# Attention on two sets of three PSUM banks, with wider exponentials and one bank for the context sums

## What was changed

- The scores go to two sets of three banks, 0-2 and 3-5, in turn (`scores_in`). A step takes up to three key tiles, so one exponential reads up to 1536 columns. The triangle of a block is one step of 1280 columns. A head has 13 steps (1, 3, 4 and 5 for the four blocks).
- Scores are always issued two steps ahead, behind the exponential that frees their set.
- All blocks put their context sums in bank 7, so the first `pv` of a block waits for signal `"n"` of the block before (it was the block before that).
- The side jobs stand behind other steps, among them the last steps of blocks.
- Query and probability buffers are three each, at other places.
- VectorE's `out` (one operation) takes the scan's chunks 12 to 15 from PSUM; ScalarE did it with three operations each. `values(15)` uses bank 4 and is issued before the first scores. The second step's scores wait for `yv_ok` of chunk 13.

```diff
         def steps_of(bi):
             qb = blocks[bi][1]
-            full = [(bi, [(kt, 0, 0), (kt + 1, 0, 512)], 1024) for kt in range(0, 4 * qb, 2)]
+            full = []
+            for k, n in ((), ((0, 2), (2, 2)), ((0, 3), (3, 3), (6, 2)), ((0, 3), (3, 3), (6, 3), (9, 3)))[qb]:
+                full.append((bi, [(k + j, 0, 512 * j) for j in range(n)], 512 * n))
             k = 4 * qb
-            return full + [(bi, [(k, 0, 0), (k + 1, 128, 512)], 896), (bi, [(k + 2, 256, 0), (k + 3, 384, 256)], 384)]
+            return full + [(bi, [(k, 0, 0), (k + 1, 128, 512), (k + 2, 256, 1024), (k + 3, 384, 896)], 1280)]
...
         def scores_in(p):
-            return 7 * 512 if p in small else wide.index(p) % 2 * 1024
+            return p % 2 * 1536
...
         def side_at(bi, i):
...
-            s = (0, 2, 6, 12)[qb] + i
+            s = (0, 1, 4, 8)[qb] + i
+            x = {0: ("q", 4 * h + 2), 2: ("q", 4 * h + 3), 5: ("q", 4 * h + 4), 6: ("k", h + 1, 0), 8: ("k", h + 1, 1),
+                 9: ("q", 4 * h + 5), 11: ("k", h + 1, 2), 12: ("k", h + 1, 3)}.get(s)
+            if h % 2 == 0 and s in (1, 3):
+                x = ("t", 4 * h - 2 + s // 2)
+            if h % 2 == 1 and s in (3, 7):
+                x = ("t", 4 * h + s // 4)
...
# TensorE, attention
-                    if place[p] == 0 and bi >= 2:
-                        on.wait_ge(*yc_ok.at(l, bi - 2, "n"))
+                    if place[p] == 0 and bi >= 1:
+                        on.wait_ge(*yc_ok.at(l, bi - 1, "n"))
...
-                            ins = pe.matmul(ps[4 + bi % 2][:, t * 66:t * 66 + 65], lhsT=PT(p)[:, c:c + 128], rhs=VA(kt, h),
+                            ins = pe.matmul(ps[7][:, t * 66:t * 66 + 65], lhsT=PT(p)[:, c:c + 128], rhs=VA(kt, h),
...
                 for p in range(len(P)):
                     on.wait_ge(*p_act.at(l, p))
-                    for n in range(p, len(P)):
-                        if issued_at[n] == p:
-                            scores_qk(l, n)
-                    if p >= 1:
-                        pv(p)
+                    if p + 2 < len(P):
+                        scores_qk(l, p + 2)
+                    pv(p)
                     for x in side_at(P[p][0], place[p]):
...
# who takes the scan's chunks out of PSUM
-        by_vector = (1, 3, 5, 7, 9, 11)
+        by_vector = (1, 3, 5, 7, 9, 11, 12, 13, 14, 15)
...
# TensorE, end of the scan
+                values(15)
                 on.wait_ge(*dl_ok.at(l, 15))
+                on.wait_ge(*v_act.at(l, 14))
                 scores_qk(l, 0)
-                on.wait_ge(*y_dve.at(l, 15, "S"))
-                scores_qk(l, 1)
-                values(15)
                 turn1(l, 13)
                 turn1(l, 14)
+                on.wait_ge(*yv_ok.at(l, 13))
+                on.wait_ge(*v_act.at(l, 15))
+                scores_qk(l, 1)
+                turn1(l, 15)
```

More of the change, by code:

```diff
@@ L175, in build @@
         MC2["rec"] = ring[0][:, 3968:3976].bitcast(F32)
-        MC2["PT2"] = ring[0][:, 2048:3072]
+        MC2["Q2"] = layout(("Q", BF16, 512), off=11264)["Q"]
         D1a = layout(("w", BF16, S_LEN), off=MC2["@ytok"] + 1024)["w"]
@@ L269, in scaled @@
             if n < 31:
-                o = 7168 + (n - 25) // 2 * 4096 + (n - 25) % 2 * 384
+                o = (3072, 11264, 3840)[(n - 25) // 2] + (n - 25) % 2 * 384
                 return xn[:, o:o + 384]
@@ L281, in sz, with sz_at @@
         def sz(i):
-            o = (i // 4) * 4096 + (i % 4) * 768
+            o = sz_at(i // 4) + (i % 4) * 768
             return xn[:, o:o + 768].bitcast(F32)
+        def sz_at(qb):
+            return qb * 4096 + (1024 if qb % 2 else 0)
         def QT(bi):
-            o = (bi // 2 % 2) * 4096 + 3072 + (bi % 2) * 512
-            return xn[:, o:o + 512]
+            return MC2["Q2"] if bi % 3 == 2 else xn[:, 4608 + bi % 3 * 8192:5120 + bi % 3 * 8192]
         def ytok(qb, t):
@@ L297, in szs @@
         def szs(qb):
-            return xn[:, qb * 4096:qb * 4096 + 3072].bitcast(F32).rearrange("p (t e) -> p t e", e=384)
+            return xn[:, sz_at(qb):sz_at(qb) + 3072].bitcast(F32).rearrange("p (t e) -> p t e", e=384)
         def PT(p):
[L301 to L304, removed]
+            return ring[0][:, 2048:3584] if p % 3 == 2 else xn[:, 3072 + p % 3 * 8192:4608 + p % 3 * 8192]
         def KT(l, h):
@@ L326, in turn_bank @@
         def turn_bank(c):
-            return 3 if c < 14 else (6, 5)[c - 14]
-        by_vector = (1, 3, 5, 7, 9, 11)
+            return 3 if c < 14 else (6, 7)[c - 14]
+        by_vector = (1, 3, 5, 7, 9, 11, 12, 13, 14, 15)
         def values_at(c):
@@ L371, in side_at @@
             h, qb = blocks[bi]
-            s = (0, 2, 6, 12)[qb] + i
[L373 to L381, removed]
+            s = (0, 1, 4, 8)[qb] + i
[5 more added lines that the diff above has]
+                x = ("t", 4 * h + s // 4)
+            if h == 5 and s == 11:
+                x = ("t", 22)
             if x is None or (x[0] == "k" and x[1] > 5) or (x[0] != "k" and not 0 <= x[1] < len(blocks)):
@@ L571, in values @@
                 def values(kt):
-                    on.wait_ge(*(v_act.at(l, kt - 1) if kt > 10 else cz_act.at(l, 15)))
-                    pe.matmul(ps[2][:, 0:384], lhsT=kvn[:, kt * 128:(kt + 1) * 128], rhs=wkv[:, :], start=True,
+                    on.wait_ge(*(mt_ok.at(l, 15) if kt == 15 else v_act.at(l, kt - 1) if kt > 10 else cz_act.at(l, 15)))
+                    pe.matmul(ps[4 if kt == 15 else 2][:, 0:384], lhsT=kvn[:, kt * 128:(kt + 1) * 128], rhs=wkv[:, :], start=True,
                               stop=True).then_inc(*v_mm.did(l, kt))
@@ L669, in side_free @@
                 if n == 6:
-                    on.wait_ge(*yb_ok.at(l, 14))
+                    on.wait_ge(*yv_ok.at(l, 14))
             def prep(l, x):
@@ L691, in scores_qk @@
                     on.wait_ge(*prep_ok.at(l, "q", bi))
-                on.wait_ge(*prep_ok.at(l, "k", h, parts[0][0] // 4))
+                on.wait_ge(*prep_ok.at(l, "k", h, max(kt for kt, q0, c0 in parts) // 4))
                 for kt, q0, c0 in parts:
@@ L705, in pv @@
                     h, qb = blocks[bi]
-                    if place[p] == 0 and bi >= 2:
-                        on.wait_ge(*yc_ok.at(l, bi - 2, "n"))
+                    if place[p] == 0 and bi >= 1:
+                        on.wait_ge(*yc_ok.at(l, bi - 1, "n"))
                     if p == 0:
                         on.wait_ge(*v_one.at(l))
-                    if p == 2:
-                        on.wait_ge(*yb_ok.at(l, 15))
-                    for kt, q0, c0 in parts:
+                        on.wait_ge(*yv_ok.at(l, 15))
+                    for kt, q0, c0 in sorted(parts):
                         for t in range(q0 // 128, 4):
                             c = c0 + t * 128 - q0
-                            ins = pe.matmul(ps[4 + bi % 2][:, t * 66:t * 66 + 65], lhsT=PT(p)[:, c:c + 128], rhs=VA(kt, h),
+                            ins = pe.matmul(ps[7][:, t * 66:t * 66 + 65], lhsT=PT(p)[:, c:c + 128], rhs=VA(kt, h),
                                             start=kt == 0 and t == 0, stop=kt == 4 * qb + t, skip_group_check=True)
@@ L720, in attention @@
                     on.wait_ge(*p_act.at(l, p))
-                    if p == 0:
-                        pv(p)
-                        on.wait_ge(*yb_ok.at(l, 13))
-                        on.wait_ge(*v_act.at(l, 15))
-                    for n in range(p, len(P)):
-                        if issued_at[n] == p:
-                            scores_qk(l, n)
-                    if p >= 1:
-                        pv(p)
+                    if p + 2 < len(P):
+                        scores_qk(l, p + 2)
+                    pv(p)
                     for x in side_at(P[p][0], place[p]):
@@ L734, in attention @@
                             prep(l, x)
-                    if p == 0:
-                        turn1(l, 15)
             def turn(l, bi):
@@ L752, in out_proj @@
                         i = tb * 8 + dc
-                        if i in (4, 5):
-                            on.wait_ge(*yc_ok.at(l, 18 + i, "n"))
                         if i >= 6:
@@ L884, in probs @@
                 on.wait_ge(*qk_mm.at(l, p))
-                if p >= 3 and issued_at[p] < p - 2:
-                    on.wait_ge(*pv_mm.at(l, p - 3))
                 act.activation(out=PT(p)[:, 0:w], in_=psa[:, scores_in(p):scores_in(p) + w], func=AF.Exp,
@@ L895, in ssd @@
             def ssd(l):
-                for c in range(19):
+                for c in range(18):
                     k = c - 1
@@ L920, in ssd @@
                         act.activation(out=V(kt).rearrange("p (h e) -> p h e", e=66)[:, :, 0:64],
-                                       in_=ps[2][:, 0:384].rearrange("p (h e) -> p h e", e=64), func=AF.Copy).then_inc(*v_act.did(l, kt))
+                                       in_=ps[4 if kt == 15 else 2][:, 0:384].rearrange("p (h e) -> p h e", e=64),
```

(18 more changed lines are left out.)

## The computation

```python
# end of branch B (6 heads of 64, scan in chunks of 128 tokens)
g = (y * jax.nn.silu(s_z)).reshape(b, s, SSD_GROUPS, D_SSD // SSD_GROUPS)
y_b = rmsnorm(g, norm_g.reshape(SSD_GROUPS, D_SSD // SSD_GROUPS), SSD_NORM_EPS)
# branch C (6 heads, keys of 64 + 32, values of 64)
sc = (einsum('bqhd,bkhd->bhqk', qn, k_nope) + einsum('bqhr,bkr->bhqk', qr, k_rope)) * scale
pr = softmax(where(kpos <= qpos, sc, -inf))
y_c = einsum('bhqk,bkhd->bqhd', pr, v) * silu(c_z)
# then
x = x + concatenate([y_a, y_b, y_c]) @ w_out
```

## Baseline

| what | value |
|---|---|
| median of 3 runs | 892.15 us (890.76 to 893.15) |
| profiled execution, its own time | 893.0 us |
| its span on the slowest core | 891.3 us (cores 886.9 to 891.3) |
| TensorE matmul busy | 799.5 us, 90% |
| ScalarE busy | 578.0 us, 65% |
| VectorE busy | 572.4 us, 64% |
| GpSimd busy | 241.3 us, 27% |
| exponentials of attention (line 887) | 160 in 138.4 us and 80 in 71.5 us |
| first and last exponential | 292.4 and 821.0 us |
| chain that ended last, by engine | TensorE 70%, VectorE 8%, ScalarE 8%, issue 6% |

### Its profile

How to read it: one execution, slowest core, us unless ns; L and a number is a source line. 1 busy time by engine, 2 the same in 40 slices (tenths; PEclk the granted TensorE clock), 3 DMA queues, 4 the chain that set the end, 5 groups by cost and what they waited for, 6 DMA issues and landing times.

```text
span 891.3 us, 17259 instructions; the slowest of 8 cores (886.9 to 891.3 us)
## 1 busy us (share of the span) xinstructions
PE 799.5 (90%) x5682; PEld 431.4 (48%) x5682; DVE 572.4 (64%) x896; ACT 578.0 (65%) x1047; POOL 241.3 (27%) x265
## 2 busy tenths in 40 slices
PE   2889999999876899999999999999987698999994
PEld 0334455445444565664444445543544455666442
DVE  1488677664788356544868576766478745554486
ACT  3782387745489999993441158765458998998433
POOL 0010000057698100006610000007768610000560
PEclk9899999999979799999999999999986889999998
DMA  7993202200000593008970220320000079100046
GB/s 195 296 211 42 37 1 42 36 25 1 1 1 2 115 242 120 3 2 156 235 160 1 37 36 1 42 36 23 1 1 1 2 161 253 63 2 1 1 169 210
DMA packets 46240, 66.05 MB, mean 74 GB/s; under 512 B 5286, under 2 KB 23258, under 8 KB 46138
## 3 DMA queue, kind: packets, MB, share of 16 engines
q1 hardware_dynamic: 27290, 47.71, 17.7%
q0 software_dynamic: 18000, 16.89, 14.0%
q10 hardware_dynamic: 864, 0.35, 0.2%
HBM read 64.74 MB, written 17.45 MB: 92 GB/s over the span
## 4 chain that ended last, share of the span: by engine, by line
PE 70%; DVE 8%; ACT 8%; issue 6%; POOL 3%; SPq 2%; DMA 2%; DVEq 0%; ACTq 0%; POOLq 0%
PE psa L397 24%; PE psa L760 12%; PE psa L695 9%; PE psa L715 5%; PE psa L649 4%; PE psa L509 4%; PE psa L678 2%; SPq L1486 2%; DMA xT_sb<-xT 2%; PE psa L421 1%; ACT xn_sb L887 1%; DVE xn_sb L1238 1%; PE psa L683 1%; POOL xT_sb L1398 1%; PE psa L492 1%
## 5 line engine op out<-in xcount | busy, mean ns | idle before, releaser
L397 PE MATMUL psa<-xn_sb,ring 128*128 128x512 bf16 (+1 forms) x1112 | 247.9, 379 | 2.0 <-ACT scr_sb L837 1.9
L397 PEld LDWEIGHTS psa<-xn_sb,ring 128*128 128x128 bf16 (+1 forms) x1112 | 107.6, 98 | 129.9 <-issue 9.2
L887 ACT ACTIVATE xn_sb<-psa 128x1024 bf16<-128x1024 f32 (+2 forms) x160 | 138.4, 894 | 8.2 <-PE psa L715 3.5
L1329 POOL DMA_DIRECT2D ring<-w_in x12 | 10.7, 894 | 395.5 <-PE psa L397 244.9
L1081 DVE SCALAR_TENSOR_TENSOR scr_sb<-scr_sb,vec_sb 128x1024 f32<-128x1024 f32 x72 | 92.1, 1284 | 26.3 <-ACT scr_sb L837 21.0
L791 ACT ACTIVATE xn_sb<-xT_sb 128x512 bf16<-128x512 f32 x96 | 58.5, 627 | 77.8 <-DVE xT_sb L1293 70.7
L887 ACT ACTIVATE ring<-psa 128x1024 bf16<-128x1024 f32 (+1 forms) x80 | 71.5, 894 | 3.9 <-PE psa L715 1.5
L695 PE MATMUL psa<-xn_sb,scr_sb 128*128 128x512 bf16 (+1 forms) x240 | 68.3, 366 | 3.6 <-DVE xn_sb L1238 1.1
L695 PE MATMUL psa<-xn_sb,ring 128*128 128x512 bf16 (+1 forms) x240 | 64.3, 346 | 4.4 <-DVE xn_sb L1238 1.8
L1038 DVE SCALAR_TENSOR_TENSOR xn_sb<-xT_sb,vec_sb,scr_sb 128x512 bf16<-128x512 f32 x64 | 48.7, 821 | 30.1 <-ACT scr_sb L800 29.9
L1293 DVE TENSOR_TENSOR xT_sb<-xT_sb,psa 128x512 f32<-128x512 f32 x64 | 43.1, 682 | 33.5 <-PE psa L760 33.5
(11 more groups left out here) (190 smaller groups left out, 1514.1 us busy)
## 6 DMA issues: line engine op xcount, KB each, us to landing
xT_sb<-xT SPq DMA_DIRECT2D x64, 256.0 KB, 12.1
x1T<-xT_sb SPq DMA_DIRECT2D x32, 256.0 KB, 8.4
xT_sb<-x1T SPq DMA_DIRECT2D x32, 256.0 KB, 14.2
outT<-xT_sb SPq DMA_DIRECT2D x32, 256.0 KB, 2.8
yT_sb<-w_in SPq DMA_DIRECT2D x8, 512.0 KB, 14.2
ring<-w_in POOLq DMA_DIRECT2D x4, 1024.0 KB, 17.4
ring<-w_in POOLq DMA_DIRECT2D x4, 768.0 KB, 8.6
ring<-w_out POOLq DMA_DIRECT2D x2, 1024.0 KB, 20.5
```

Source lines behind the costliest of these rows:

```text
L397: ins = pe.matmul(ps[psi][0:m, :], lhsT=W(s, kc, c0, m), rhs=XN(tb, kc), start=kc == 0, stop=kc == 7)
L887: act.activation(out=PT(p)[:, 0:w], in_=psa[:, scores_in(p):scores_in(p) + w], func=AF.Exp, scale=scale).then_inc(*p_act.did(l, p))
```

## Timing with the edit

Run time went up by 2.4%.

The changed kernel took 915.45 us (median), the kernel before, on the same chip, 892.65 us. The ratio is 1.0244, 95% interval 1.0225 to 1.0262: slower by 22.8 us. The forecast was 897 us, at most 909. Executions in which the cores of one die showed a lower granted clock are left out of every ratio here, though the medians count them: one of the changed kernel (1009 us), one of the kernel that frees the bank first (929 us), and two of the kernel with the scan's chunks on VectorE alone (915 and 1001 us).

The account below looks back on a forecast made before the run. The prediction took attention to be bound by ScalarE and TensorE together. Minus 14, minus 3 and plus 18 us or more, with overlaps shrinking the gain, made about plus 5: 897 us, range 883 to 909.

Parts of the forecast that it names:

- the right side: Whole kernel: slower than before by over 0.3%, given a chance of 0.58.
- What bounds attention: Attention: bound by ScalarE and TensorE together, busy 23.97 and 23.95 us in 25 us of it.
- What the wide exponentials save: ScalarE in attention: seven fewer exponentials a head over 12 heads, about 14 us less ScalarE time.
- The last chunks: Scan: its last chunks leave ScalarE, 1 to 2 us less a layer, minus 3 in the sum.
- The mechanism: Block boundaries: first context sums wait for the finish of the block before, with side jobs in front of that finish.
- the size of the stalls: ScalarE in attention: stands some 2.4 us a head, less in the last head, about 25 us in all.
- the old idling: Attention in the kernel before: about 6 to 8 us already lost to such idling.
- plus 18: ScalarE in attention: the added standing, entered in the sum as plus 18 us or more.
- The chain at the head's end: Head's end: scores, context sums, side jobs and finish take 4.3 us against 3.3 of exponentials; ScalarE stands about 1 us.
- The sum: Whole kernel: minus 14, minus 3, plus 18 or more, overlaps making the gain smaller: about plus 5 us.
- The other side's strongest way: Attention: finish and side jobs fit behind longer exponentials, ScalarE stays fed, about 879 us; faster by over 0.3%: chance 0.28.

## Review

### Why the forecast had the right side and too small a size

The main cause of the slowdown is the single context bank, which VectorE frees late because the freeing instructions (reciprocal and multiplication) stand in its queue behind the side job of the block's last step. Putting those two instructions ahead of the side job, and nothing else, took the changed kernel from 915.4 to 891.4 us; giving it a second context bank, with all sizes of work kept, took it to 888.0 us; one bank in the old 20-step kernel took that from 893.5 to 929.9 us, and the better order brought it to 900.6 us.

Point by point:

- **What bounds attention.** The forecast said ScalarE and TensorE together, each near 24 of 25 us. This held: a handover that is late on one leaves both idle, and in the same 25 us of the first layer's attention they fell to 19.9 and 20.4 us.
- **What the wide exponentials save.** Seven fewer a head were to save 14 us; the sum of their durations fell by 12.0 us (209.9 to 197.9). Nearly right.
- **The last chunks.** The forecast was 3 us less in all, by ScalarE's relief; VectorE taking them in the kernel before, alone, measured 2.4 us less (1.3 to 3.6). The size fits, but the trace doesn't show that it came from ScalarE's path.
- **The mechanism.** The forecast named the wait for the block before and the side jobs ahead of the freeing. The trace shows TensorE waiting at all 46 boundaries, 37.0 us in all, and the runs named above confirm it.
- **The step that failed: the size of the stalls.** The forecast priced ScalarE's standing at 1.0 us at a head's end, 0.8 behind the one-step block and 0.6 at the two later boundaries, 2.4 a head and 25 in all, and took the old idling of 6 to 8 off, which left plus 18. ScalarE in fact waited 47.2 us in front of exponentials, 3.9 a head, against 9.3 before: plus 37.9. Two things were missed.
  - The idling that stays even with two banks was put at nothing. With a second context bank the same wide steps still leave 20.7 us of such waits; 26.5 of the 47.2 us go with the bank, near the forecast's 25. So 25 was nearly right as the price of the bank, but not as the whole of the idling. Of the 19.9 us missing (37.9 against 18), 1.5 are the bank's, 11.4 are new waits that two banks leave, and 7 are the old idling, taken off a price that in size covered the bank alone. In one head, the gaps of the changed kernel were 1.90 us at the head's end, 0.68 behind the one-step block and 0.95, 0.20, 0.57 and 0.21 later on; with two banks 0.85, none, and 0.25, 0.20, none and 0.46 (and 0.18 in both at the head's second step).
  - The chain at the head's end was to take 4.3 us against 3.3 of supplied exponentials. It took 5.1, from 352.19, where the old head's last exponential ended, to 357.33, where the triangle's began. TensorE ended the context sums at 353.30, after 1.11 us instead of 0.75, and the next key side job's matmul at 353.89, after 0.59 instead of 0.2: it lasted 0.38, and started 0.21 late because side jobs share one PSUM bank and the copy of the key job before it (352.67 to 353.36) had to leave it first. That shared bank is a link that the forecast left out.
- **The sum.** The forecast's terms, minus 14, minus 3 and plus 18, make plus 1; the rest up to plus 5 was a round allowance for "or more" and for overlaps. Measured over the attention of both layers, ScalarE's busy time fell by 12.0 us, not 17, and its idle time rose by 34.6, not 18, which makes plus 22.6 against 22.8 measured for the kernel. The 5 us missing in the first term are overlaps of one exponential with the next, which got fewer (the last section shows them). The 16.6 us missing in the second are most of the miss of 18.5 us in the time.
- **The other side's strongest way.** The saved fixed costs were to come through at about 879 us if ScalarE stayed fed as before. Even with two context banks the kernel took 888.0 us, since ScalarE still waits 20.7 us for TensorE, 11.4 more than before. In one head 0.42 of a 0.85 us gap were two waits of TensorE for a copy out of the side jobs' bank; the cause of the rest (the triangle as one step, the larger sets, or the side jobs' places) stays open.

VectorE takes its instructions in order. The changed kernel's trace shows it: the context sums had ended at 353.30 and VectorE was idle from 353.36 to 353.99, yet it started their reciprocal only at 354.72, behind the side job's copy. The Trainium skill says so too, in "PSUM — Partial Sum Buffer", section "Engine vs sequencer instructions": "ScalarE/VectorE/GpSimdE queues are strict FIFO." The trace agrees.

Sharing one bank between two blocks would be no way out: a block's sums are four groups of 65 columns, two blocks' are 520, and the banks of this kernel are 512 columns apart. The Trainium skill, "PSUM — Partial Sum Buffer", section "PSUM bank collisions raise a hardware error", gives the rule to guard PSUM by bank and quadrant, not by address. By that rule two blocks in one bank would have to wait for each other even if they fitted; no run here shows it.

### What to carry to other kernels

When a double-buffered PSUM bank becomes single, the time from its last write to its release enters the path at every use: look in the releasing engine's queue for anything ahead of the release, and put the release first. Here that order was worth 24 us with the wide steps and 29 with the narrow ones, while the bank itself, once freed early, cost 3.5 to 7. When a stall is priced by one chain, follow every queue that the chain touches, the side work's own buffer too, and don't take its price for all the idling: coarser steps idled more here (20.7 us against 9.3) even with two banks.

### What the runs showed of the hardware that was not expected

Exponentials out of PSUM that follow each other overlap. One of 1536 columns lasts 1.45 us, but the next starts 1.33 us after it (360.59 and 361.92 in the changed kernel). Before, one of 1024 lasts 1.02 us and the next starts 0.93 us after it:

```profile
355.38 1.02 ACT L887 ACTIVATE ring<-psa 128x1024 bf16<-128x1024 f32 x1 [0.16 <-PE psa L695]
...
356.31 1.02 ACT L887 ACTIVATE xn_sb<-psa 128x1024 bf16<-128x1024 f32 x1
```

So merging exponentials saves less on a ScalarE that is always fed than their durations say. In the first layer's attention the durations of exponentials fell from 105.0 to 98.9 us, and 2.7 us of the scan's chunks went, together 8.8; ScalarE's busy time, with overlaps counted once, fell by only 6.0 (102.2 to 96.2). Part of that difference is due to the gaps, which leave nothing to overlap; how much was not measured. The Trainium skill states for ScalarE ("ScalarE: Activation LUTs", section "What ACT_TABLE_LOAD costs") that back-to-back activations overlap by about 93 ns; the trace agrees at 1024 columns, with 0.09 us, and shows a little more, 0.12, at 1536.
